# Attention output by token tile: tile 0 inside the row loop, tiles 1 and 2 from kept high parts

## The diff under test

The second chunk of `xo` (columns 512 to 1023) gets a loop of its own, `output_by_tile`. Its high parts are no longer written to `w_pair` but to `kept`, which holds all 8 rows. Inside the row loop PE does, for each row, all three matmuls of tile 0 and the low-part matmuls of tiles 1 and 2 (five in all, six for row 0); behind the loop come 16 matmuls of tile 1 and 7 of tile 2 with the kept high parts. The number of matmuls stays 64. Square sums are taken by half rows: ACT takes those of the first 512 columns between the weight splits of the second chunk, and those of the last 512 when a tile's second half has been added to `x`. The adds, the scaling and the transposes' copies are put into a new order, tile by tile.

```diff
--- before.py
+++ after.py
@@ -293,6 +293,7 @@
         ss, std, rstd = small[:, 0:3], small[:, 3:6], small[:, 6:9]
         mss, mstd, mrstd = small[:, 9:11], small[:, 11:13], small[:, 13:15]
         eps_c, one_c = small[:, 15:16], small[:, 16:17]
+        half_ss, half_mean = small[:, 55:58], small[:, 58:61]
         nmx, rsum, rinv_p = small[:, 17:29], small[:, 29:41], small[:, 41:53]
 
         u = view(arena, 20480, 3, D)
@@ -378,6 +379,7 @@
         s_both = view(p_hl, 0, KD, 2 * NS)
         acc_tmp = view(shared, 0, 2, 512)
         mT_hi, mT_lo = view(v_hl, 0, KD, MEM), view(v_hl, KD * MEM, KD, MEM)
+        kept = view(v_hl, 0, KD, 512)
         phl = [view(p_hl, 0, 2 * NP_), view(p_hl, 2 * NP_, 2 * NP_), view(uT_split, 2 * D, 2 * NP_)]
         vhl = [view(v_hl, 0, 2, D), view(v_hl, 2 * D, 2, D), view(uT_split, 0, 2, D)]
 
@@ -444,7 +446,10 @@
             raw = W[(WC[name] + local) % 2]
             if by_feature(name):
                 return raw[:, 2 * q:2 * q + 2, bass.ds(i * P, P)], split_pair(q, part)
-            return raw[:, i * 2 + q // 2, (q % 2) * 2 * P:(q % 2 + 1) * 2 * P], split_row(q, part)
+            cols = slice((q % 2) * 2 * P, (q % 2 + 1) * 2 * P)
+            if name[:2] == "xo" and local == 1 and part == 0:
+                return raw[:, i * 2 + q // 2, cols], kept[:, i * 2 + q // 2, cols]
+            return raw[:, i * 2 + q // 2, cols], split_row(q, part)
 
         def p_block(b):
 
@@ -1042,8 +1047,36 @@
                                                  start=m == 0, stop=m == 1)
                     last.then_inc(d_filled, 1)
                 features = {2 * h + k - 2: n for n, h, k in av_order(l) if k >= 2}
-                for c in range(2):
-                    token_major(f"xo{l}", f"xo{l}", c, TILES, base=3 * c, k_ready=lambda k: features[k] + 1)
+                token_major(f"xo{l}", f"xo{l}", 0, TILES, k_ready=lambda k: features[k] + 1)
+                output_by_tile(l)
+
+            def output_by_tile(l):
+
+
+                banks = [d_bank(DJ[f"xo{l}"] + 3 + t) for t in range(3)]
+                for k in range(KD):
+                    ready = SPLIT[f"xo{l}", 1][0] + 2 * k + 2
+                    w_lo = w_pair[:, k % 2, 1, :]
+                    pe.wait_ge(w_hi_ready, ready)
+                    for part in (uT_hi, uT_lo):
+                        pe.matmul(banks[0], part[:, k, 0:P], kept[:, k, :], start=k == 0 and part is uT_hi, stop=False, skip_group_check=True)
+                    if k == 0:
+                        pe.matmul(banks[2], s_both[:, 0, :], kept[:, 0, :], start=True, stop=False, skip_group_check=True)
+                    pe.wait_ge(w_lo_ready, ready)
+                    pe.matmul(banks[1], uT_hi[:, k, P:2 * P], w_lo, start=k == 0, stop=False, skip_group_check=True)
+                    pe.matmul(banks[2][0:NS, :], s_both[:, k, 0:NS], w_lo, start=False, stop=False, skip_group_check=True)
+                    last = pe.matmul(banks[0], uT_hi[:, k, 0:P], w_lo, start=False, stop=k == KD - 1, skip_group_check=True)
+                    if k < KD - 1:
+                        last.then_inc(quarter_used, 2)
+                last.then_inc(d_filled, 1)
+                for k in range(KD):
+                    for part in (uT_hi, uT_lo):
+                        last = pe.matmul(banks[1], part[:, k, P:2 * P], kept[:, k, :], start=False, stop=k == KD - 1 and part is uT_lo,
+                                         skip_group_check=True)
+                last.then_inc(d_filled, 1)
+                for k in range(1, KD):
+                    last = pe.matmul(banks[2], s_both[:, k, :], kept[:, k, :], start=False, stop=k == KD - 1, skip_group_check=True)
+                last.then_inc(d_filled, 1)
 
             def sample_bands():
 
@@ -1214,15 +1247,31 @@
                 act.activation(std[0:rows, t:t + 1], ss[0:rows, t:t + 1], ACT.Sqrt, bias=eps_c[0:rows, :], scale=1.0 / D
                                ).then_inc(std_ready, 1)
 
+            def first_half_stats(l, t):
+
+                rows, x_half = TILES[t][1], slice(0, 512)
+                act.wait_ge(d_emptied, DJ[f"xo{l}"] + 1 + t)
+                step(act.activation(u[0:rows, t, x_half], x[0:rows, t, x_half], ACT.Square, accum_out=half_ss[0:rows, t:t + 1]))
+                step(act.activation(half_mean[0:rows, t:t + 1], half_ss[0:rows, t:t + 1], ACT.Identity, bias=eps_c[0:rows, :],
+                                    scale=1.0 / D))
+
+            def last_half_stats(l, t):
+
+                rows, x_half = TILES[t][1], slice(512, D)
+                act.wait_ge(*x_ready(f"fn{l}", t))
+                step(act.activation(u[0:rows, t, x_half], x[0:rows, t, x_half], ACT.Square, accum_out=ss[0:rows, t:t + 1]))
+                act.activation(std[0:rows, t:t + 1], ss[0:rows, t:t + 1], ACT.Sqrt, bias=half_mean[0:rows, t:t + 1], scale=1.0 / D
+                               ).then_inc(std_ready, 1)
+
             def norm_stats(norm):
 
                 act.activation(small[:, 54:55], one_c, ACT.Sqrt)
                 for t in ORDER[norm]:
                     row_stats(norm, t)
 
-            def copy_transposes(stage, tiles):
-
-                for n, before, bank, hi, lo in turned(stage, tiles):
+            def copy_transposes(stage, tiles, jobs=slice(None)):
+
+                for n, before, bank, hi, lo in list(turned(stage, tiles))[jobs]:
                     act.wait_ge(d_filled, n + 1)
                     act.activation(hi, bank, ACT.Copy).then_inc(turned_hi, 1)
 
@@ -1373,7 +1422,8 @@
                 for t in range(2):
                     keep_values(1, t)
                 upper_chunk(f"xo{l}", 0, 1)
-                upper(f"xo{l}", 1)
+                upper_chunk(f"xo{l}", 1, 0)
+                upper_chunk(f"xo{l}", 1, 1, lambda t: first_half_stats(l, t))
 
             def memory(l):
                 if l:
@@ -1414,8 +1464,13 @@
                                 quarters=quarters)
 
 
-                upper_pq(0, DJ[f"xo{l}"] + 5)
-                copy_transposes(f"fn{l}", TILES)
+                act.activation(small[:, 54:55], one_c, ACT.Sqrt)
+                last_half_stats(l, 0)
+                upper_pq(0, DJ[f"xo{l}"] + 3)
+                last_half_stats(l, 1)
+                copy_transposes(f"fn{l}", TILES, slice(0, 2))
+                last_half_stats(l, 2)
+                copy_transposes(f"fn{l}", TILES, slice(2, 6))
                 for m in range(HP):
                     n = AJ[f"pq{l}"] + m
                     if m + 1 < HP:
@@ -1584,7 +1639,6 @@
                             upper_chunk("memka1", 0, 0)
                 memory(l)
                 attend(l)
-                norm_stats(f"fn{l}")
                 peer(l)
             norm_stats("final")
 
@@ -1621,10 +1675,11 @@
                     dve.wait_ge(turned_hi, before + 1)
                     dve.tensor_tensor(lo, bank, hi.bitcast(F32), ALU.subtract).then_inc(d_emptied, 1)
 
-            def add_to_x(stage, halves=(0, 1)):
+            def add_to_x(stage, halves=(0, 1), tiles=(0, 1, 2)):
 
                 for c in halves:
-                    for t, (off, rows) in enumerate(TILES):
+                    for t in tiles:
+                        rows = TILES[t][1]
                         dst = x[0:rows, t, c * 512:(c + 1) * 512]
                         bank = full(DJ[stage] + 3 * c + t)
                         ins = dve.tensor_tensor(dst, bank[0:rows, :], dst, ALU.add)
@@ -1872,7 +1927,11 @@
                         dve.tensor_tensor(uT_lo[:, b, 0:NP_], bank[:, 0:NP_], uT_hi[:, b, 0:NP_].bitcast(F32), ALU.subtract)
                         dve.tensor_tensor(s_both[:, b, NS:], bank[:, NP_:], s_both[:, b, 0:NS].bitcast(F32), ALU.subtract
                                           ).then_inc(d_emptied, 1)
-                add_to_x(f"xo{l}")
+                add_to_x(f"xo{l}", (0,))
+                add_to_x(f"xo{l}", (1,), (0,))
+                scale_rows(f"fn{l}", 2 + 3 * l, 4 if l == 0 else 8, (0,))
+                add_to_x(f"xo{l}", (1,), (1, 2))
+                scale_rows(f"fn{l}", 2 + 3 * l, 4 if l == 0 else 8, (1, 2))
 
             def best16(tiles):
 
@@ -2004,7 +2063,6 @@
                                              ).then_inc(rows_used, 1)
 
             def peer(l, norm):
-                scale_rows(f"fn{l}", norm, 4 if l == 0 else 8)
                 empty_transposes(f"fn{l}", TILES)
 
                 step(dve.memset(v16, 0.0))
```

## The program it belongs to

```python
def rmsnorm(x, g):
    xf = x.astype(F32)
    y = xf * lax.rsqrt(jnp.mean(xf * xf, axis=-1, keepdims=True) + EPS) * g.astype(F32)
    return y.astype(x.dtype)

def cross_attend(u, k, v, w_q, w_o):
    ...
    o = jnp.einsum('bhtm,bmhd->bthd', p, v).reshape(B, T, D_MODEL)
    return o @ w_o
...
for i in range(DEPTH):          # DEPTH = 2
    ...
    xp = xp + cross_attend(rmsnorm(xp, g_xattn[i]), kp, vp, w_xq[i], w_xo[i])
    xs = xs + cross_attend(rmsnorm(xs, g_xattn[i]), cache_mem_k[i], cache_mem_v[i], w_xq[i], w_xo[i])
    xp = xp + peer(rmsnorm(xp, g_ffn[i]), w_peer_q[i], peer_keys[i], peer_u[i], peer_v[i])   # q = u @ w_q first
    xs = xs + peer(rmsnorm(xs, g_ffn[i]), w_peer_q[i], peer_keys[i], peer_u[i], peer_v[i])
```

## Baseline

| | before |
|---|---|
| time, median of 3 runs | 2406.72 us (2406.36 to 2407.03) |
| the profiled execution: its own time | not listed apart from those runs |
| the profiled execution: span | 2404.2 us |
| PE busy | 2351.8 us (98%) |
| PE weight loads (PEld) busy | 2087.1 us (87%) |
| DVE busy | 1496.3 us (62%) |
| ACT busy | 1279.4 us (53%) |
| POOL busy | 1465.7 us (61%) |
| granted TensorE clock, mean | 0.993 |
| chain that ended last | PE 64%, POOL 20%, issue 11%, DVE 2% |

### Its profile

How to read it: one execution, slowest core, us unless ns; L and a number is a source line. 1 busy time by engine, 2 the same in 40 slices (tenths; PEclk the granted TensorE clock), 3 DMA queues, 4 the chain that set the end, 5 groups by cost and what they waited for, 6 DMA issues and landing times.

```text
span 2404.2 us, 42914 instructions
## 1 busy us (share of the span) xinstructions
PE 2351.8 (98%) x13862; PEld 2087.1 (87%) x13862; DVE 1496.3 (62%) x3025; ACT 1279.4 (53%) x2864; POOL 1465.7 (61%) x1819
## 2 busy tenths in 40 slices
PE   7999999999999999999999999999999999999998
PEld 7766878998999999888887877998999999888886
DVE  3235345897753333788886554898663433688886
ACT  4444534455775555444455444455775555455554
POOL 6644636689668888773210336689668888774210
PEclk9999999999999999999999999999999999999999
DMA  6222533344789887999987333244698887899994
GB/s 229 110 105 100 205 116 123 106 151 147 249 272 287 256 275 245 323 351 327 353 321 293 133 140 115 88 159 138 222 301 261 272 272 245 314 351 318 359 336 159
DMA packets 219901, 548.72 MB, mean 228 GB/s; under 512 B 49601, under 2 KB 135617, under 8 KB 194446
## 3 DMA queue, kind: packets, MB, share of 16 engines
q1 hardware_dynamic: 78430, 377.19, 43.9%
q0 software_dynamic: 30768, 113.60, 12.7%
q10 hardware_dynamic: 110592, 56.63, 9.1%
HBM read 478.81 MB, written 68.55 MB: 228 GB/s over the span
## 4 chain that ended last, share of the span: by engine, by line
PE 64%; POOL 20%; issue 11%; DVE 2%; ACT 1%; POOLq 1%; DMA 1%; SPq 0%; ACTq 0%; DVEq 0%
PE psum L1068 28%; POOL w_split L719 19%; PE psum L827 7%; PE psum L828 6%; PE psum L829 6%; PE psum L862 5%; PE psum L867 3%; PE psum L1126 2%; PE psum L1023 1%; PE psum L1041 1%; POOLq L718 1%; POOL w_split L470 1%; PE psum L859 1%; DMA w_ring<-peer_v 0%; ACT w_split L1259 0%
## 5 line engine op out<-in xcount | busy, mean ns | idle before, releaser
L719 POOL TENSOR_TENSOR w_split<-w_ring,w_split 128x256 fp32r<-128x256 f32 x1152 | 887.7, 784 | 233.2 <-ACT w_split L1402 170.0
L827 PE MATMUL psum<-uT_split,w_split 128*128 128x320 f32 x2560 | 815.0, 318 | 12.5 <-POOL w_split L719 6.4
L828 PE MATMUL psum<-uT_split,w_split 128*128 128x320 f32 x2560 | 794.2, 310 | 0.0
L829 PE MATMUL psum<-uT_split,w_split 128*128 128x320 f32 x2560 | 793.8, 310 | 0.0
L1402 ACT ACTIVATE w_split<-w_ring 128x256 fp32r<-128x256 f32 x1152 | 473.1, 418 | 463.4 <-PE psum L829 447.4
L827 PEld LDWEIGHTS psum<-uT_split,w_split 128*128 128x128 f32 x2560 | 483.6, 189 | 32.9 <-POOL w_split L719 13.7
L828 PEld LDWEIGHTS psum<-uT_split,w_split 128*128 128x128 f32 x2560 | 484.1, 189 | 0.1
L829 PEld LDWEIGHTS psum<-uT_split,w_split 128*128 128x128 f32 x2560 | 483.3, 189 | 0.0
L1068 PE MATMUL psum<-v_hl,p_hl 128*128 128x512 f32 x2064 | 482.7, 389 | 0.2 <-DVE p_hl L2076 0.2
L1068 PEld LDWEIGHTS psum<-v_hl,p_hl 128*128 128x128 f32 x2064 | 386.9, 188 | 82.7 <-issue 1.6
L2070 DVE TENSOR_TENSOR arena<-arena 128x256 f32<-128x256 f32 x256 | 178.1, 732 | 326.0 <-ACT arena L1536 259.2
(11 more groups left out here) (297 smaller groups left out, 2577.3 us busy)
## 6 DMA issues: line engine op xcount, KB each, us to landing
w_ring<-peer_u SPq DMA_DIRECT2D x128, 1024.0 KB, 5.2
w_ring<-peer_v SPq DMA_DIRECT2D x256, 512.0 KB, 5.8
arena<-gates ACTq DMA_DIRECT2D x28, 1024.0 KB, 9.6
gates<-w_ring POOLq DMA_DIRECT2D x20, 1024.0 KB, 7.8
weighed<-arena ACTq DMA_DIRECT2D x36, 512.0 KB, 6.9
arena<-weighed SPq DMA_DIRECT2D x36, 512.0 KB, 7.1
w_ring<-w_pq SPq DMA_DIRECT2D x8, 2048.0 KB, 7.8
gates<-arena POOLq DMA_DIRECT2D x10, 1024.0 KB, 8.7
```

The costliest lines, as they stand in the source:

```text
L719: pool.tensor_tensor(split_pair(q, 1), quarter(raw, m, q), split_pair(q, 0).bitcast(F32), ALU.subtract).then_inc(w_lo_ready, 1)
L827: pe.matmul(bank[:, 0:TOK], hi, uT_hi[:, k, :], start=k == 0, stop=False)
L828: pe.matmul(bank[:, 0:TOK], hi, uT_lo[:, k, :], start=False, stop=False)
L829: last = pe.matmul(bank[:, 0:TOK], lo, uT_hi[:, k, :], start=False, stop=k == KD - 1)
```

## A guess before measuring

The prediction took the last tile's sum and DVE's work behind it to release the projection: plus 2 to 3 us over two layers, about cancelled by a low clock avoided or shortened, giving 2407.5 us, range 2402 to 2411.5.

## On the chip

The edit hardly moved the run time (+0.14%).

| | before | with the change |
|---|---|---|
| time, median of 21 runs each | 2407.10 us (2405.00 to 2411.14) | 2410.72 us (2407.59 to 2415.88) |
| ratio to before, 95% interval | | 1.0014 (1.0008 to 1.0020) |
| the profiled execution: span | 2404.2 us | 2407.6 us |
| layer 0: first chunk's first add to second chunk's first add | 14.95 us | 14.20 us |
| layer 0: from there to VectorE's last subtraction | 9.93 us | 12.56 us |

The kernel became 0.14% slower, 3.6 us. It runs from the first add of chunk one (VectorE, 362.02 us before, 361.93 after) to a mark in the projection: the eight subtractions that GpSimd does without a break behind a wait of 2.26 us for ScalarE (427.29 us before, 428.27 after; every kernel here has this wait at this place). Both lie in the same layer, so the stretch doesn't carry what differs ahead of it from profile to profile.

A forecast was written before the change was run, and what follows sets the result against it.

The forecast's parts named there:

- the last sum sets the start: Behind the second chunk's loop: 23 matmuls end the last sum about 3.3 us later, about 7.5 us of DVE work follows.
- the loop falls to GpSimd's pace: Second chunk's row loop: five matmuls per row let POOL's 1.43 us set the pace; tile 0's sum about 1.5 us earlier.
- plus 2 to 3 us: Query projection's start: about 1 to 1.5 us later in each layer, plus 2 to 3 us over both.
- The clock: Gap before the projection: longer PE work may avoid or shorten the low clock, about 2.8 us per layer; somewhat under one half.
- The cancelling half of the sum: Projection's start in both layers: the gain from a low clock avoided or shortened about cancels the plus 2 to 3 us.
- the strongest way to slower: Transposes and projection: clock falls anyway, later, and ACT order delays the last tile; 3 us per layer, 2413 us; slower 0.08.

## Looking back

### Why the prediction was right

The prediction was: no change within 0.2%, 2407.5 us, range 2402 to 2411.5. Measured were 2410.72 us beside 2407.10 before, 0.14% slower, at the upper end of the range. The call and the range came out right, but the sum behind them only in one half. It set a later start of the projection against a gain from TensorE's clock; the later start came, somewhat larger than forecast, and the gain hardly came. That the time still lay inside the range, 0.8 us below its upper end, is in part luck.

**The main cause.** VectorE's serial work between the first sum and the query projection bounds this part, and the change put 2.37 us of waits into it. Before, VectorE ran its adds, scalings and subtractions in 9.93 us without a break. With the change the first sum came 0.75 us earlier, but the same work took 12.56 us. The waits in it are 1.19 us for ScalarE's square and root of tile 0, because tile 0's scaling now stands ahead of the other adds, and 0.28 and 0.90 us for the sums of tiles 1 and 2 behind the loop. The projection so started 1.89 us later in layer 0 (26.71 us instead of 24.82 after the first chunk's add) and 1.55 us later in layer 1.

**The step "the last sum sets the start".** The prediction held that the 23 matmuls behind the loop bring the last sum 3.3 us later and that 7.5 us of VectorE follow it. It held: in layer 0 the last sum came at 381.32 us (the tail's 379.57 plus 1.75) instead of about 377.4, 3.9 us later, and the last subtraction ended 7.4 us behind it, with no wait between. But it is not the only bound. With 21 of those 23 matmuls left out, VectorE's work still took 11.61 us, 1.68 above before; with the old loop put back and only the new order kept it was 11.61 as well. So the order alone makes 1.68 us, and the tail adds 0.95 on top. The prediction did not name the wait for tile 0's square at all.

**The step "the loop falls to GpSimd's pace".** The prediction took a row at GpSimd's own 1.43 us and, with something off for the half-row squares, the first sum 1.5 us earlier; measured were 0.75. The part mis-sized is the row time: 1.61 us. The change kept ScalarE's wait for TensorE's row of two rows earlier, although the buffer that ScalarE now writes holds all eight, so GpSimd waited 0.40 us in each pair of rows. With that wait moved to GpSimd, and the banks of tiles 1 and 2 asked for behind tile 0's, the first sum came another 2.09 us earlier; with the banks asked for one by one and tile 2 in the loop too, 2.79 us. That the half-row squares took none of the gain is not shown by a run, since with whole-row squares ScalarE's loop also took another form, and the first sum came 0.45 us later. The trace of the kernel with the change has no sign that they held it: behind each of the two squares that stand between splits ScalarE waited another 0.40 and 0.22 us for TensorE.

**The step "plus 2 to 3 us".** The prediction had the projection start 1 to 1.5 us later in each layer. It was 1.89 and 1.55 us, 3.4 in sum. The last sum was 0.6 us later than forecast, about what the loop's missing 0.75 us gives, and the 7.5 us behind it held.

**The clock.** The prediction said that TensorE works longer into the gap, so that the low clock might be avoided or shortened, about cancelling the loss. The price was about right: with matmuls that nobody reads in TensorE's gaps the clock stayed at 1.00, and the stretch from the first chunk's add to the projection's steady pace (the mark at GpSimd's subtractions) fell by 2.54 and 2.26 us on the kernel before and 1.74 and 2.52 us with the change, beside the 2.8 us that the prediction put down. But the change by itself did not avoid it. The clock fell later, at 385.6 instead of 382.2 us in layer 0, and came back at about 392.5 in both kernels. So the low stretch did become shorter, 6.8 instead of 10.2 us in either layer, but in the gap more than in the projection: the projection's low part shrank from 5.6 to 3.8 us in layer 0 and gave back 0.8 of the 1.89 us; in layer 1 it grew from 5.0 to 5.5 us and gave back nothing. The cancelling half of the sum, which had to be 2 to 3 us to cancel, came to 0.6. So the clock did what the prediction named as the strongest way to slower: it fell anyway, only later. The prediction gave slower a chance of 0.08 and priced that way at 3 us per layer, with ScalarE's order delaying the last tile as well; that delay did not come, since VectorE waited for no square of tile 2.

**Half-row squares.** With nothing else changed, VectorE's work in layer 0 took 9.93 us and the kernel 2407.99 us beside 2407.83 before: no effect on the time. ScalarE's squares were already hidden behind VectorE's adds.

**What stays open.** The stretch from the first chunk's add to the projection's steady pace grew by 1.07 and 1.78 us in the two layers. That explains 2.85 of the 3.6 us and lies inside the 95% interval of the loss, 1.9 to 4.8. For two kernels with the old loop and ScalarE's new order the stretch explains less of the loss: with VectorE's adds first 1.4 us where the loss's interval begins at 3.4, with VectorE's new order 1.6 where it begins at 1.9. In their profiles the part between the two layers' stretches, which no edit touches, was 1.8 to 2.2 us longer than before (1025.6 and 1026.0 instead of 1023.8 us). The traces show where: about 930 us behind the start of layer 0's steady pace, at sixteen transposes in layer 1, the granted clock lay at 0.50 for 3.4 us, where it stayed at 1.00 before and with the change. With that the sums are 3.2 and 3.8 us. The same dip stands in the profile of the kernel with half-row squares alone, which is no slower than before, so one profile each can't tell whether the dip belongs to these kernels. Why it fell there stays open.

### What to carry to other kernels

Before a tile is finished early, find the engine whose serial work follows all tiles: an early first tile helps only as far as that engine then runs without a break. Putting a tile's second step ahead of the other tiles' first steps buys a wait for each engine in between, so fill the wait with the next tile's first step. When a buffer is made deeper, move the waits that belonged to the shallow one; and a short gap in which TensorE idles is to be priced with the low clock behind it.

### What the runs showed of the hardware

The granted clock is no function of the program alone. The kernel before ran 78 times beside the experiments. Its mean granted clock was 0.990 to 0.997, and its time went with it: 2400.7 us on average in the 4 runs at 0.997, 2404.0 in the 6 at 0.995, 2407.7 in the 34 at 0.993 and 2409.6 in the 4 at 0.991. From its fastest to its slowest run the one kernel spreads over 12 us, three times what the change cost.

One place where it shows is a group of sixteen transposes in layer 1, some 90 us ahead of the part that is changed; no edit touches it. Busy time by stretch there, in the kernel before and in the one with the old loop put back and the new order kept (PEclk third from the end):

```profile
1357.20:1360.70 3.50, 3.50 (x29) 3.50 (x28) 2.77 (x6) 0.74 (x2) 3.02 (x5) 1.00 0.81 323
1360.60:1364.10 3.50, 3.50 (x18) 3.49 (x17) 3.11 (x7) 0.00 (x0) 2.89 (x5) 0.51 0.92 379
```

The sixteen transposes took 1.8 us at 1.00, from the first one's start to the matmul behind them, and 3.1 us in the dip. Four of the thirteen profiles have this dip, and the part between the two layers' stretches is 1025.6 to 1026.0 us in them, in the other nine 1023.2 to 1024.9.

The projection's start is another. In the kernel with half-row squares only, nearly the same code ran in both layers, and VectorE waits for nothing in either, yet the stretch from the first chunk's add to the projection's steady pace was 62.72 us in layer 0 and 65.66 in layer 1. The busy time by stretch shows the clock around the projection's start (PEclk third from the end):

```profile
386.00:387.00 1.00, 0.93 (x7) 0.93 (x8) 0.96 (x3) 1.00 (x5) 0.00 (x0) 0.83 0.99 414
387.00:390.00 3.00, 2.78 (x14) 2.07 (x13) 2.93 (x5) 2.14 (x4) 0.89 (x2) 0.50 0.61 254
390.00:391.00 1.00, 0.63 (x7) 0.45 (x6) 1.00 (x3) 0.78 (x3) 1.00 (x2) 0.96 0.50 188
391.00:394.00 3.00, 2.10 (x14) 2.13 (x15) 1.34 (x5) 0.55 (x3) 1.93 (x4) 1.00 0.42 117
1475.00:1476.00 1.00, 0.52 (x5) 0.28 (x3) 1.00 (x1) 1.00 (x3) 1.00 (x2) 0.75 0.92 393
1476.00:1485.00 9.00, 7.13 (x31) 6.57 (x32) 5.41 (x11) 3.03 (x7) 3.94 (x4) 0.50 0.14 57
1485.00:1486.00 1.00, 1.00 (x6) 1.00 (x5) 0.00 (x0) 0.03 (x1) 0.73 (x1) 0.63 0.00 0
```

In layer 0 the low clock (0.50, the 1.2 GHz of the two levels) lasted from about 386.7 to 390.1 us and had ended before the projection began at about 392; in layer 1 it lasted from 1475.5 to 1485.7 us and took the projection's first 4.7 us with it. Of the 2.94 us between the layers 0.79 is a later start of the projection (25.61 us behind the first chunk's add instead of 24.82), since two of VectorE's scalings took 1.78 and 1.56 us in layer 1 instead of 1.28. The other 2.15 us come behind the start, with the low clock; that is the order of what the matmuls that nobody reads won, 2.1 to 2.4 us per layer.

The Trainium skill, page "TensorE: Matmul & The Clock Gate", Part 1 on the clock gate, has the low level as the default and says that activity releases it. The three runs with such matmuls in the gap, 13 to 24 per layer, agree as far as they go: kept busy, TensorE stayed at 1.00 from the gap into the projection, in both layers.
